# The front of a two-block kernel by rows of k: modulation summed by VectorE, sixteen open half banks

## What was changed

The first eight dense panels are made anew: panel k holds the 128 rows of block k of `w_in` for all of v and u (128 x 2048). All sixteen output blocks are summed at once, each in half a bank, over the eight panels. The modulation weights are laid out transposed: a panel is two blocks of 128 outputs by 1024 inputs, and VectorE multiplies each with silu(c), which a broadcast DMA puts on all partitions, and sums along the row into one column of `mod`. No product or turn on TensorE is left for it. Before each front panel k comes the panel with scale and shift of block k; the other sixteen stand behind dense panels of the middle (ten) and of the gates (six, the first two of them split just before the scan starts). The root of the first norm is Ln and Exp on ScalarE in place of Sqrt and a reciprocal, `x` comes in four parts, the bias rows use four banks, and the projection for dt is behind the first z panel.

```diff
 
-FRONT = (
-    two_panels("mod", 2) + two_panels("mod", 0) + [("v", 0, 0), ("v", 1, 0), ("u", 0, 0)]
-    + two_panels("mod", 3) + two_panels("mod", 1)
-)
+FRONT = sum([[("mod", k, 0), ("front", 0, k)] for k in range(KD)], [])
 MIDDLE = (
-    [("v", 0, 1), ("v", 1, 1), ("u", 0, 1), ("u", 1, 0), ("u", 1, 1)]
-    + two_panels("z", 0) + two_panels("xbc", 4) + two_panels("z", 1) + two_panels("xbc", 6) + two_panels("z", 2)
+    two_panels("z", 0) + two_panels("xbc", 4) + two_panels("z", 1) + two_panels("xbc", 6) + two_panels("z", 2)
     + two_panels("xbc", 0) + two_panels("z", 3) + sum([two_panels("xbc", g) for g in (1, 2, 3, 5, 7)], [])
 )
-
-MOD_BEHIND = (2, 3, 4, 5, 6, 8, 9, 11, 13, 15, 17, 19, 20, 21, 23, 25)
+GATES = sum([two_panels(name, g) for name in ("gate_a", "gate_b", "branch_gm") for g in range(2)], [])
+
+MOD_BEHIND = (1, 2, 4, 5, 6, 8, 9, 12, 13, 16, 24, 25, 26, 27, 28, 29)
 
 
...
         if n in MOD_BEHIND:
-            k = MOD_BEHIND.index(n)
-            rows.append(("mod", 4 + k // 2, k % 2))
+            rows.append(("mod", KD + MOD_BEHIND.index(n), 0))
     return rows
 
 
-PLAN = (
-    FRONT + with_mod(MIDDLE)
-    + sum([two_panels(name, g) for name in ("gate_a", "gate_b", "branch_gm") for g in range(2)], [])
-    + [("branch_ssm", g, p) for p in range(4) for g in range(2)]
-)
-MOD_AT = (3, 7)
-ROWS = 3
+PLAN = FRONT + with_mod(MIDDLE + GATES) + [("branch_ssm", g, p) for p in range(4) for g in range(2)]
 
 PLAN_BANKS = {
-    ("v", 0): (0, 1), ("v", 1): (2, 4), ("u", 0): (5, 6), ("u", 1): (0, 1), ("z", 0): (2, 4), ("xbc", 4): (0, 1),
+    ("v", 0): (2, 4), ("v", 1): (5, 6), ("u", 0): (7, 0), ("u", 1): (1, 3), ("z", 0): (2, 4), ("xbc", 4): (0, 1),
     ("z", 1): (2, 4), ("xbc", 6): (0, 1), ("z", 2): (2, 4), ("xbc", 0): (0, 1), ("z", 3): (2, 4),
     ("xbc", 1): (0, 1), ("xbc", 2): (2, 4), ("xbc", 3): (0, 1), ("xbc", 5): (2, 4), ("xbc", 7): (0, 1),
...
+    holder = {bank: (stage, g, h) for stage in ("v", "u") for g in range(2) for h, bank in enumerate(PLAN_BANKS[stage, g])}
+    before_it = {}
+    for stage, g, p in DENSE[KD:]:
         if p == 0:
...
@@ -477,21 +454,21 @@
 
         @block.sync
         def _(sp):
-            sp.dma_start(c_f[:, :], c_in).then_inc(S["c_loaded"], 16)
             sp.dma_start(rel[0:32, :], rel_in).then_inc(S["rel_loaded"], 16)
             sp.dma_start(onehot[:, :], onehot_in).then_inc(S["rel_loaded"], 16)
-            sp.dma_start(cols[:, :], cols_in).then_inc(S["params_loaded"], 16)
-            sp.dma_start(xb, x_in).then_inc(S["x_loaded"], 16)
+            sp.dma_start(c_row[:, :], c_in.to_broadcast([P, D])).then_inc(S["c_loaded"], 16)
+            for b in range(0, KD, 2):
+                sp.dma_start(xb[:, b:b + 2, :], x_in[:, b:b + 2, :]).then_inc(x_landed[b // 2], 16)
             for r in range(RAW):
                 sp.dma_start(raw[:, r, :], panels[r]).then_inc(loaded[r], 16)
+                if r == 0:
+                    sp.dma_start(cols[:, :], cols_in).then_inc(S["params_loaded"], 16)
 
 
             for q in range(RAW, len(PLAN) + RAW):
                 name, g, p = PLAN[q - RAW]
-                if name == "mod" and MOD_ORDER.index(g) < ROWS:
-                    sp.wait_ge(S["mod_used"], 2 * MOD_ORDER.index(g) + p + 1)
-                elif name == "mod":
-                    sp.wait_ge(S["mod_summed"], 2 * (MOD_ORDER.index(g) - ROWS) + p + 1)
+                if name == "mod":
+                    sp.wait_ge(S["mod_used"], g + 1)
                 else:
                     sp.wait_ge(panel_lo, 2 * (AT[name, g, p] + 1))
...
+            pool.wait_ge(S["rev_copied"], 6)
+            pool.wait_ge(S["rev_other"], 2)
+            pool.dma_start(skew.rearrange("q (h t) -> q h t", t=BIAS_COLS), rev[:, :, :]).then_inc(S["rev_stored"], 16)
             pool.dma_start(ws[:, :, :], ws_in).then_inc(S["ws_loaded"], 16)
             pool.memset(bs[:, :], 0.0).then_inc(S["bs_clear"], 1)
             pool.wait_ge(S["bs_clear"], 1)
             pool.dma_start(bs[0:1, :], bs_in).then_inc(S["ws_loaded"], 16)
             pool.dma_start(bs[32:33, :], bs_in).then_inc(S["ws_loaded"], 16)
-            pool.wait_ge(S["rev_copied"], HEADS // 2)
-            pool.wait_ge(S["rev_other"], HEADS // 2)
-            pool.dma_start(skew.rearrange("q (h t) -> q h t", t=BIAS_COLS), rev[:, :, :]).then_inc(S["rev_stored"], 16)
             pool.wait_ge(S["ws_loaded"], 48)
 
...
@@ -799,31 +774,18 @@
                         last.then_inc(first_bank_done, 1)
                 last.then_inc(half_used, 1)
 
-            def mod_panel(j, p):
-
-
-                q = PLAN.index(("mod", j, p))
-                k = MOD_ORDER.index(j)
-                if p == 0 and k >= 2:
-                    pe.wait_ge(S["mod_taken"], k - 1 if k < 4 else k)
-                pe.wait_ge(loaded[q % RAW], 16 * (q // RAW) + 16)
-                for c in range(4):
-                    last = pe.matmul(banks[COPY * c:COPY * c + COPY, mod_bank(j), :], c_r[:, 4 * p + c, :],
-                                     raw[:, q % RAW, c * CHUNK:c * CHUNK + CHUNK], start=p == 0, stop=p == 1)
-                last.then_inc(S["mod_used"], 1)
-
-            def mod_columns(j):
-
-                k = MOD_ORDER.index(j)
-                if k < ROWS:
-                    pe.wait_ge(S["mod_rowed"], k + 1)
-                else:
-                    pe.wait_ge(S["mod_summed"], 2 * (k - ROWS + 1))
-                    pe.wait_ge(S["mod_taken"], k if k > ROWS else 2)
-                for m in range(4):
-                    last = pe.matmul(banks[:, mod_bank(j), m:m + 1], mod_rows(j)[:, m * P:m * P + P], ones[:, 0:1],
-                                     start=True, stop=True)
-                last.then_inc(S["mod_turned"], 1)
+            def front_half(k, half):
+
+                pe.wait_ge(panel_lo, 2 * k + half + 1)
+                pe.wait_ge(S["norm_lo"], k + 1)
+                for b in range(KD):
+                    bank = PLAN_BANKS["u" if half else "v", b // BANKS][b % BANKS // 2]
+                    acc, at = banks[:, bank, b % 2 * T:b % 2 * T + T], half * D + b * P
+                    pe.matmul(acc, w_lo[:, k % SPLIT, at:at + P], H[:, k, 0, :], start=k == 0 and b % 2 == 0, stop=False)
+                    pe.matmul(acc, w_hi[:, k % SPLIT, at:at + P], H[:, k, 1, :], start=False, stop=False)
+                    last = pe.matmul(acc, w_hi[:, k % SPLIT, at:at + P], H[:, k, 0, :], start=False,
+                                     stop=k == KD - 1 and b % 2 == 1)
+                last.then_inc(half_used, 1)
 
             def stats(n, mean, stage=None):
...
@@ -883,9 +845,9 @@
             def bias_rows(first, n):
 
                 for h in range(first, first + n):
-                    if h >= 2:
-                        pe.wait_ge(S["rev_other" if h % 2 else "rev_copied"], h // 2)
-                    to = banks[:, 1 + h % 2, :]
+                    if h >= 4:
+                        pe.wait_ge(S["rev_other" if h % 2 else "rev_copied"], h // 2 - 1)
+                    to = banks[:, h % 4, :]
                     pe.matmul(to, rel_r[:, 0, h:h + 1].to_broadcast([33, P]), onehot_r[:, :], start=True, stop=False)
 
             pe.wait_ge(S["consts_ready"], 7)
             pe.wait_ge(S["rel_split"], 2)
-            bias_rows(0, HEADS)
-            pe.wait_ge(S["c_silu"], 1)
-            mod_panel(2, 0)
-            mod_panel(2, 1)
+            bias_rows(0, 4)
             stats(0, False, "x")
-            mod_panel(0, 0)
-            mod_panel(0, 1)
-            mod_columns(2)
-            mod_columns(0)
-            pe.wait_ge(S["rev_copied"], HEADS // 2)
-            pe.wait_ge(S["rev_other"], HEADS // 2)
+            bias_rows(4, 4)
+            pe.wait_ge(S["rev_copied"], 6)
 
 
             def dt_projection():
                 pe.wait_ge(S["wdt_lo"], 1)
+                pe.wait_ge(half_taken["u"], taken_count("u", 0, 0))
                 for t in range(TT):
                     acc = banks[:, 7, t * 64:t * 64 + 64]
...
-            plan_half(AT["v", 0, 0], 1, H, normed_x)
-            mod_panel(3, 1)
-            for half in range(2):
-                plan_half(AT["v", 1, 0], half, H)
-            mod_columns(3)
-            plan_half(AT["u", 0, 0], 0, H)
...
+            load_table(ACT.Silu)
             act.wait_ge(S["c_loaded"], 16)
-            act.wait_ge(S["c_zero"], 1)
-            act.activation(c_r[:, :, 0], c_f[:, :], ACT.Silu).then_inc(S["c_silu"], 1)
-            load_table(ACT.Sqrt)
-            for h in range(0, HEADS, 2):
-                act.wait_ge(S["rev_done"], h + 1)
-                act.activation(rev[:, h, :], banks[:, 1, :], ACT.Copy).then_inc(S["rev_copied"], 1)
-            act.wait_ge(S["x_loaded"], 16)
-            for half in range(2):
-                act.activation(by_group(sq)[:, half, :, :], by_group(xb)[:, half, :, :], ACT.Square)\
-                    .then_inc(S["squares"], BANKS)
+            act.activation(c_row[:, :], c_row[:, :], ACT.Silu).then_inc(S["c_silu"], 1)
```

(257 more changed lines are left out.)

87 lines of the change are left out of this document (32 added, 55 removed).

## The program it belongs to

```python
c_act = jax.nn.silu(c)                                   # c: 1 x 1024
mod = (c_act @ w_mod[l] + b_mod[l])[:, None, :]          # w_mod: 1024 x 6144
sh1, sc1, g1, sh2, sc2, g2 = jnp.split(mod, N_MOD, axis=-1)
h = rms_norm(x) * (1.0 + sc1) + sh1                      # x: 256 x 1024
proj = h @ w_in[l]
u, v, z, xbc, dt_raw, gate_a, gate_b = jnp.split(proj, offs, axis=-1)
y_a = sgu_branch(u, v, gm_norm_w[l], gm_ws[l], gm_bs[l])
y_b = ssd_branch(z, xbc, dt_raw, ...)                    # conv, silu, scan in chunks of 128
```

## Where the time went without the edit

| what | before |
| --- | --- |
| median of 3 runs | 1569.75 us (1569.31 to 1569.9) |
| the profiled execution: its time, its span | 1571.29 us, 1569.6 us |
| TensorE matmul busy | 1531.2 us, 98% |
| VectorE, ScalarE, GpSimd busy | 1008.8, 778.2, 176.0 us |
| share of TensorE in the chain that ended last | 90% |
| second and fourth modulation panel multiplied from | 14.44 us, 19.41 us |
| granted TensorE clock, 20 to 40 us | 0.83 |
| 40 to 60 us: DMA share, rate | 1.00, 402 GB/s |
| 240 to 250 and 250 to 260 us: TensorE busy | 8.12 us, 5.40 us |

### Profiler output for the unedited kernel

The page is one execution under the profiler, slowest core; times in us unless marked ns, Lnnn a source line. Parts: engine busy times, 40 slices in busy tenths (PEclk is TensorE's granted clock), DMA queues, the critical chain, the costliest instruction groups (busy, mean ns, idle before and its releaser), DMA issues.

```text
span 1569.6 us, 30091 instructions
## 1 busy us (share of the span) xinstructions
PE 1531.2 (98%) x12455; PEld 1496.8 (95%) x12455; DVE 1008.8 (64%) x1298; ACT 778.2 (50%) x1013; POOL 176.0 (11%) x164
## 2 busy tenths in 40 slices
PE   8999998989999999999999999999999999999997
PEld 5999997989999999999998999999999999999997
DVE  5898996676766456555576675555755548765545
ACT  4555556664555435444454554444544445554443
POOL 0300002451100010000130030001300013030001
PEclk9999999999999999999999999999999999999999
DMA  8976865544555554555544335555455553455550
GB/s 315 379 295 207 307 233 175 196 147 161 189 199 178 188 186 165 184 187 188 188 158 165 135 137 186 186 187 189 151 176 184 187 188 117 153 190 185 187 188 28
DMA packets 43497, 296.00 MB, mean 189 GB/s; under 512 B 5147, under 2 KB 7323, under 8 KB 8844
## 3 DMA queue, kind: packets, MB, share of 16 engines
q1 hardware_dynamic: 41244, 284.44, 50.2%
q0 software_dynamic: 2160, 10.22, 1.8%
HBM read 291.44 MB, written 3.19 MB: 188 GB/s over the span
## 4 chain that ended last, share of the span: by engine, by line
PE 90%; DVE 6%; ACT 2%; issue 1%; DMA 1%; ACTq 0%; SPq 0%; DVEq 0%
PE banks L668 21%; PE banks L667 21%; PE banks L665 20%; PE banks L793 6%; PE banks L796 6%; PE banks L795 6%; DVE w_lo L1672 2%; DVE XS L1820 1%; ACT w_hi L1222 1%; PE banks L677 1%; PE banks L682 1%; PE banks L679 1%; DVE H L1828 1%; PE banks L824 1%; DMA raw<-in_panels 0%
## 5 line engine op out<-in xcount | busy, mean ns | idle before, releaser
L1672 DVE TENSOR_TENSOR w_lo<-raw,w_hi 128x1024 fp32r<-128x1024 f32 x490 | 615.5, 1265 | 443.2 <-ACT w_hi L1222 437.8
L1222 ACT ACTIVATE w_hi<-raw 128x1024 fp32r<-128x1024 f32 x490 | 515.1, 1057 | 562.2 <-PE banks L668 407.3
L665 PE MATMUL banks<-H,w_lo 128*128 128x256 f32 x1696 | 478.3, 282 | 2.9 <-DVE w_lo L1672 1.9
L668 PE MATMUL banks<-H,w_hi 128*128 128x256 f32 x1696 | 479.2, 283 | 0.0
L667 PE MATMUL banks<-H,w_hi 128*128 128x256 f32 x1696 | 478.9, 282 | 0.0
L665 PEld LDWEIGHTS banks<-H,w_lo 128*128 128x128 f32 x1696 | 320.4, 189 | 3.7 <-DVE w_lo L1672 2.5
L668 PEld LDWEIGHTS banks<-H,w_hi 128*128 128x128 f32 x1696 | 320.1, 189 | 0.0
L667 PEld LDWEIGHTS banks<-H,w_hi 128*128 128x128 f32 x1696 | 319.8, 189 | 0.0
L668 PE MATMUL banks<-HH,w_hi 128*128 128x256 f32 x960 | 271.3, 283 | 0.0
L667 PE MATMUL banks<-HH,w_hi 128*128 128x256 f32 x960 | 271.1, 282 | 0.0
L665 PE MATMUL banks<-HH,w_lo 128*128 128x256 f32 x960 | 270.5, 282 | 0.0
(11 more groups left out here) (295 smaller groups left out, 1885.9 us busy)
## 6 DMA issues: line engine op xcount, KB each, us to landing
raw<-in_panels SPq DMA_DIRECT2D x269, 1024.0 KB, 4.8
rows<-cum_rows POOLq DMA_DIRECT2D x16, 384.0 KB, 4.1
bias_rows<-rev POOLq DMA_DIRECT2D x1, 2048.0 KB, 15.8
XS<-in_x_t SPq DMA_DIRECT2D x1, 1024.0 KB, 6.9
near<-bias_rows POOLq DMA_DIRECT2D x8, 128.0 KB, 3.4
out_t<-XS SPq DMA_DIRECT2D x4, 256.0 KB, 2.6
ws<-in_ws_t POOLq DMA_DIRECT2D x1, 512.0 KB, 8.9
cols<-in_cols SPq DMA_DIRECT2D x1, 180.0 KB, 2.4
```

What stands on the lines that cost most here:

```text
L665: pe.matmul(acc, w_lo[:, panel_slot, at:at + P], operand[:, kk, 0, :], start=starts and c == chunks[0], stop=False)
L668: return pe.matmul(acc, w_hi[:, panel_slot, at:at + P], operand[:, kk, 0, :], start=False, stop=stops and c == chunks[-1])
L1222: act.activation(w_hi[:, sl, w], raw[:, r, w], ACT.Copy).then_inc(panel_hi, 1)
L1672: vec.tensor_tensor(w_lo[:, sl, w], raw[:, r, w], w_hi[:, sl, w], ALU.subtract).then_inc(panel_lo, 1)
```

## Measured

Run time went up by 0.67%.

| | before | after |
| --- | --- | --- |
| median | 1569.9 us (7 runs, 1568.9 to 1570.9) | 1581.73 us (7 runs, 1575.91 to 1583.41) |
| ratio to before | | 1.0067, 95% interval 1.0056 to 1.0078 |
| profiled execution, span | 1571.29, 1569.6 us | 1582.18, 1580.5 us |
| TensorE matmul busy | 1531.2 us | 1521.2 us |
| VectorE busy | 1008.8 us | 1012.4 us |

A forecast was written before the change was run, and what follows sets the result against it. It took TensorE, busy nearly without a gap from 24.80 us, as the bound. 12 + 6 - 6 - 3.5 is 8.5, plus some 2 us, about 10 us won: 1560 us, 8 times in 10 between 1551 and 1568.

The forecast's parts named there:

- I put 3 to 4 us of the 17 on the path: Scan: of six modulation panels there or just ahead, 2.9 us of VectorE each, 3 to 4 us would lengthen the kernel.
- About 12 us leave the path if VectorE keeps up.: TensorE's dense work: dropping transposing multiplications (10.6 us) and two modulation panels (1.07 us each) saves about 12 us.
- The DMA keeps up.: Front: loading two panels takes the DMA 5 us, so it keeps pace.
- 6.5 us for each k, bound by VectorE, so 6 us are lost.: Front: VectorE needs 6.5 us per panel against TensorE's 5.7, so 7 times 0.8, nearly 6 us, are lost.
- 6 us won at the start.: Start: the first dense matmul becomes possible near 19 us instead of 24.80 us, winning 6 us.
- Some 2 us more because fewer waits of the first block stand at the half clock.: First block: fewer waits at half the clock would win some 2 us more.
- the prediction's slow case: Scan and front: all six panels on VectorE's chain (17 us), sixteen multiplications 0.3 us dearer each (5 us): about 1578 us.

## Afterwards

### Why the prediction was wrong

It said 1560 us, between 1551 and 1568, and faster with a chance of 0.85. The kernel takes 1581.73 us against 1569.9, 1.0067 times as long.

- **The main cause: waits of TensorE that the change made, with slower products behind them.** From 31 to 400 us TensorE is idle for 26.3 us instead of 11.3, and its mean granted clock is 0.95 instead of 0.99, which eats more than the work taken off it. The waits lie in two places: the scan, and the panels at and behind the end of the front. Neither place alone is the cause. With the sums in the scan cut short the kernel took 1570.38 us, and with the argument of dt computed sooner and the bias rows stored later, and the scan left as it is, 1570.64 us: either way as long as before the change.

- **The step that failed: "I put 3 to 4 us of the 17 on the path".** The prediction saw that two modulation panels stand just ahead of the scan and four in it. The stretch of the scan's twelve gate and branch panels grew by 9.5 us (97.5 to 107.0 us), nearly three times the term: 5.1 us are waits, and 4.4 us come from a mean granted clock of 0.90 instead of 0.96 over the same 711 products. With the same panels loaded and only their sums in the scan cut from 1024 to 8 inputs, the kernel took 1570.38 us, and the stretch 99.6 us; with the six panels moved to the middle it took 1573.51 us and the stretch 97.9 us. Not the number of panels counted but their place: one stood directly ahead of the decayed scores (VectorE's product that TensorE's next step of the scan waits for) and raised that wait from 4.6 us to 7.1, its own 2.5 us; one, nearly as close, made a new wait of 2.8 us; the first of the six cost 0.1 us, and no wait is seen for the others. Behind the new wait TensorE ran at half its clock for a while (38 products in the 6 us from 290 us, against 117 in 14 us with the sums cut). No term of the sum stood for that.

- **"About 12 us leave the path if VectorE keeps up."** The size was right, partly by luck: of the 10.6 us of turns, 2.0 us (the first sixteen, at 20.40 us) lay ahead of the dense work and not behind its start, and eight further turns of another form (1.0 us) were not counted. The products did go: TensorE is busy for 10 us less, and over thirteen panels of z and xbc in the middle, where nothing else differs much, the changed kernel is 4.2 us quicker (76.0 us against 80.3). The condition failed elsewhere.

- **A wait that the sum did not have.** The dt projection was moved behind the first z panel, so that one dense panel, and no longer two, lies between it and the sum of v's squares on TensorE (84.5 to 92.0 us, where it was 63.5 to 76.5). VectorE still computed the argument of dt (a bias added to the projection) behind the remainders of a panel that ScalarE rounded only after TensorE's next half, a table load of 1.28 us and an eviction of z. TensorE, whose sum of v's squares waits for that argument because both use the same bank, stood still for 3.9 us, and ran at half its clock from 96 to 99 us. With that one piece of work put ahead of the remainders the wait was 0.8 us, the three panels behind the front took 22.6 us instead of 28.8, and the kernel 1574.2 us. That the distance between a product and the work that waits for it had changed, and not only the amount of work, was in the diff, and the prediction did not price it.

- **"The DMA keeps up."** It did for seven of the eight front panels, which end 5.7 us apart. The store of the bias rows (2 MB) and the load of ws then share the DMA engines with the last front panels, which are needed at that pace; the eighth panel took 10.3 us instead of 5.7. With the store started later it took 5.7 us, and the kernel 1576.5 us. The Trainium skill says in "DMA: Bandwidth & Descriptors", under "Issuing engines are not separate DMA queues", that transfers started by GpSimd and by SyncE run on the same 16 engines and interleave. The trace agrees: the store, started by GpSimd, takes 11.9 us to land beside the panels started by SyncE, from 50 to 70 us the DMA share is 1.01, and VectorE waits 2.1 us for a panel.

- **"6.5 us for each k, bound by VectorE, so 6 us are lost."** Wrong in the pessimistic direction. From 24 to 56 us VectorE waits for nothing in the trace, and a cycle takes it 5.76 us, against 5.69 us from one front panel to the next on TensorE. By their own durations the operations of one cycle come to 6.2 us, but each starts before the one ahead of it is recorded as ended (1.14 us apart at 1.22 us each). This term was nothing, though VectorE had no slack left either.

- **"6 us won at the start."** Only 1.8 us were won (22.99 us against 24.80). The first modulation panel and its sums were in time (done at 18.1 us); the root of the norm was not, as its Ln and Exp, which could have followed the variance at 15.6 us, stood in ScalarE's queue behind four copies of bias rows (16.34 to 19.5 us), which wait in turn for products that TensorE makes behind the norm's sums. This is read from the trace and was not tried.

- **"Some 2 us more because fewer waits of the first block stand at the half clock."** The sign was wrong: with the new waits the mean granted clock from 31 to 400 us fell from 0.99 to 0.95.

Two of the misses, the start and the front's pace, nearly cancel. The rest is waits that the change created. With the argument of dt computed sooner, the bias rows stored later and the six panels moved out of the scan, all at once, the kernel takes 1569.53 us, 0.9991 (0.9979 to 1.0002) of before: the loss is gone, and the gain of 10 us that was forecast is not there either. Part of each cure moved into the next wait: 4.4 us at the sum of v's squares, 3.0 us for VectorE's remainders late in the middle. The cures do not add up, as either place's cure alone gives back some 11 us by the medians, and how much the scan's panels cost once the front is cured stays open between 1 and 5.5 us. That the prediction's slow case, about 1578 us, lies near the result is luck: it had all 17 us of the six panels on the path, where the stretch lost 9.5 us, and dearer multiplications in the front, which were cheaper.

### What to carry to other kernels

Work taken off a bound engine is worth its time only where the engine that takes it over has slack in the same stretch and at the same place of its queue; in a chain from step to step, such as a scan, look for each added piece of work whether it stands directly ahead of what the next step waits for. Where it does, price it at its full time plus the slower clock behind the new wait, even though the engine's busy share is 72%: here six pieces of 2.5 us cost 5.1 us in waits and 4.4 us in clock. When a piece of work is moved by a panel, look on every engine at what now stands between it and the work that waits for it, above all at splits that wait for the very engine that waits. A bulk store that was harmless in a stretch bound by TensorE has to be looked at again when the stretch becomes one that needs 2 MB for each 5.7 us.

### What the runs showed of the hardware

- The wait is not the whole price of a gap. In the changed kernel TensorE waited 3.9 us and then made 11 products in the 3 us from 96 to 99 us at a granted clock of 0.50 (1.2 GHz); at full clock it makes 26 or so (87 in 10 us).
- The clock also fell where TensorE had no wait in the trace. The granted clock was 0.50 from 65 to 68 us before and from 86 to 89 us after, both times a little behind the dt projection (60.0 to 63.5 and 81.1 to 84.5 us), whose 32 products have only 64 or 32 columns, and TensorE made 17 products in 3.2 us there. Among the six other kernels this happened in one, so it is not sure to follow.
- A small VectorE operation can be held by GpSimd. In the kernel with all three moves, beside GpSimd's fold of v's squares (2.35 and 1.26 us), an addition of 128 x 64 with both inputs in SBUF took 2.06 us and the next one 1.31 us, while the copy and the addition just ahead, which read PSUM, took 0.21 and 0.22 us (the addition takes 0.22 us when GpSimd is idle). The Trainium skill says in "SBUF — State Buffer", under "SBUF: two separate sides", that the port pair shared by VectorE and GpSimd is an exclusive lock and not a bandwidth split, and, under "Who interferes with whom", that a VectorE operation with two SBUF inputs contends with a GpSimd instruction that reads SBUF; the trace agrees.
- The form that sums along the row costs next to nothing more: 1.22 us for 128 x 1024 as for a plain subtraction of that size, and 0.08 us for the read of the sum.
- The executions of the changed kernel spread over 7.5 us (1575.91 to 1583.41), those of before over 2.0 us in the same runs. In the profiled ones the end of front panel 7 lies between 72.1 and 77.1 us wherever the store stands at its early place, and the number and place of the stretches at half clock differ with it.
